# Placing the large SBUF tiles of an fp32r transformer trunk at multiples of 2048 bytes

### What is the reference?

```python
# x: (1, 256, 2048) float32; 2 layers; D_FF = 5632
for layer in range(DEPTH):
    h = rms_norm(x, mix_norm[layer])
    if layer % 2 == 0:      # gated linear recurrence (8 heads) + spatial-gating MLP
        mix = even_mixer(h, w_ab_in, ..., w_ab_out)     # 2048 x 6144 in, 2048 x 2048 out
    else:                   # sliding-window attention, 32 heads on 4 KV heads
        mix = window_attention(h, w_qkv, ..., w_c_out)  # 2048 x 2560 in, 2048 x 2048 out
    x = x + mix
    h = rms_norm(x, ffn_norm[layer])
    g, u = split(h @ w_ffn_in[layer])                   # 2048 x 11264
    x = x + (silu(g) * u) @ w_ffn_out[layer]            # 5632 x 2048
return rms_norm(x, final_norm)
```

### What does the change do?

The first tile now begins at 2048, the next multiple of 2048 that is free, so that `raw`, `w_hi`, `w_lo`, `x`, `xT_hi` and `xT_lo` all do. Behind them 8 KB are kept for `bias` (and what shares its place) and 76 KB for the scratch region, whose tiles lie at multiples of 1 KB from its start. The small tiles, which lay between `xT_lo` and `bias`, come last. No instruction, size or wait differs.

```diff
+LINE = 2048
...
-        place = [nc.sbuf_base + 31 - (nc.sbuf_base + 31) % 32]
+        place = [-(-nc.sbuf_base // LINE) * LINE]
...
         xT_lo = sb("xT_lo", [P, KT, T], F32R)
+        KB = 1024
+        bias_at = place[0]
+        scratch = bias_at + 8 * KB
+        place[0] = scratch + 76 * KB
         consts = sb("consts", [P, N_CONST, P])
...
-        bias_at = place[0]
-        bias = sb("bias", [P, C_KV, 2, 2, P])
-        scratch = place[0]
+        small_end = place[0]
+        bias = sb("bias", [P, C_KV, 2, 2, P], at=bias_at)
         bvn = sb("bvn", [P, 1024], at=bias_at)
-        KB = 1024
```

More of the change, by code:

```diff
@@ L186, in trunk @@
         pT = sb("pT", [P, 4, 4, P], at=r1 + 36 * KB)
-        assert end <= nc.sbuf_usable_end, (end, nc.sbuf_usable_end)
+        assert end == scratch + 76 * KB and small_end <= nc.sbuf_usable_end, (end, small_end, nc.sbuf_usable_end)
         rel_dram = nc.dram_tensor("rel_dram", [C_HEADS, CHUNK, 192], F32, kind="Internal").ap()
```

### What did one profiled run look like?

The page is one execution under the profiler, slowest core; times in us unless marked ns, Lnnn a source line. Parts: engine busy times, 40 slices in busy tenths (PEclk is TensorE's granted clock), DMA queues, the critical chain, the costliest instruction groups (busy, mean ns, idle before and its releaser), DMA issues.

```text
span 2099.6 us, 26580 instructions
## 1 busy us (share of the span) xinstructions
PE 2081.8 (99%) x9578; PEld 1724.5 (82%) x9578; DVE 1242.8 (59%) x1438; ACT 990.7 (47%) x1227; POOL 72.6 (3%) x136
## 2 busy tenths in 40 slices
PE   8999999999999999999999999999999999999998
PEld 6888888888888888888888887888888888888886
DVE  5656777655555655556557477655565655656555
ACT  6745655554444444444445466454443444434443
POOL 0000000100000000000000000100000000000000
PEclk9999999999999999999999999999999999999999
DMA  8755444877666766667655644767666666666662
GB/s 262 229 182 169 161 141 148 257 228 215 201 213 199 226 203 202 210 199 229 203 190 179 193 146 139 227 221 229 211 203 219 201 210 207 206 217 202 204 209 100
DMA packets 215416, 419.33 MB, mean 200 GB/s; under 512 B 15200, under 2 KB 20096, under 8 KB 215232
## 3 DMA queue, kind: packets, MB, share of 16 engines
q1 hardware_dynamic: 202832, 386.97, 57.4%
q0 software_dynamic: 8736, 27.27, 4.6%
q10 hardware_dynamic: 3792, 4.34, 0.8%
HBM read 401.10 MB, written 17.29 MB: 199 GB/s over the span
## 4 chain that ended last, share of the span: by engine, by line
PE 97%; DVE 1%; ACT 1%; DMA 0%; issue 0%; ACTq 0%; SPq 0%
PE ps L1230 93%; PE ps L1337 1%; ACT probs L674 1%; PE ps L1256 0%; PE ps L1537 0%; PE ps L1512 0%; DVE w_lo L746 0%; DMA x<-in_x 0%; DVE probs L1106 0%; PE ps L1373 0%; PE ps L1290 0%; PE ps L1350 0%; PE ps L1310 0%; PE ps L1525 0%; PE ps L1359 0%; PE ps L1297 0%
## 5 line engine op out<-in xcount | busy, mean ns | idle before, releaser
L746 DVE TENSOR_TENSOR w_lo<-raw,w_hi 128x1024 fp32r<-128x1024 f32 x728 | 868.5, 1221 | 534.4 <-ACT w_hi L383 532.8
L383 ACT ACTIVATE w_hi<-raw 128x1024 fp32r<-128x1024 f32 x728 | 758.4, 1059 | 826.4 <-PE ps L1230 593.5
L1230 PE MATMUL ps<-w_hi,xT_hi 128*128 128x512 f32 x1952 | 764.0, 391 | 1.1 <-DVE xT_lo L765 1.1
L1230 PE MATMUL ps<-w_hi,xT_lo 128*128 128x512 f32 x1952 | 761.0, 390 | 0.0
L1230 PE MATMUL ps<-w_lo,xT_hi 128*128 128x512 f32 x1952 | 761.0, 390 | 0.0
L1230 PEld LDWEIGHTS ps<-w_hi,xT_hi 128*128 128x128 f32 x1952 | 367.2, 188 | 77.9 <-DVE xT_lo L765 1.5
L1230 PEld LDWEIGHTS ps<-w_hi,xT_lo 128*128 128x128 f32 x1952 | 367.1, 188 | 76.5
L1230 PEld LDWEIGHTS ps<-w_lo,xT_hi 128*128 128x128 f32 x1952 | 367.3, 188 | 75.3
L1230 PE MATMUL ps<-w_lo,h0T_hi 128*128 128x512 f32 x640 | 252.3, 394 | 0.0
L1230 PE MATMUL ps<-w_hi,h0T_hi 128*128 128x512 f32 x640 | 251.1, 392 | 0.0
L1230 PE MATMUL ps<-w_hi,h0T_lo 128*128 128x512 f32 x640 | 248.6, 388 | 0.0
(11 more groups left out here) (183 smaller groups left out, 1015.2 us busy)
## 6 DMA issues: line engine op xcount, KB each, us to landing
raw<-in_w_ffn_in SPq DMA_DIRECT2D x352, 512.0 KB, 4.5
raw<-in_w_ffn_out SPq DMA_DIRECT2D x176, 512.0 KB, 4.3
raw<-in_w_ab_in SPq DMA_DIRECT2D x96, 512.0 KB, 4.6
raw<-in_w_qkv SPq DMA_DIRECT2D x40, 512.0 KB, 4.4
raw<-in_w_ab_out SPq DMA_DIRECT2D x32, 512.0 KB, 5.0
raw<-in_w_c_out SPq DMA_DIRECT2D x32, 512.0 KB, 4.7
hid_dram<-hid_blk POOLq DMA_DIRECT2D x20, 512.0 KB, 3.3
hid_rows<-hid_dram POOLq DMA_DIRECT2D x80, 128.0 KB, 5.0
```

Source lines behind the costliest of these rows:

```text
L383: act.activation(w_hi[:, s, :], raw[:, s % RAWS, :], ACT.Copy).then_inc(hi_ready, 1)
L746: dve.tensor_tensor(w_lo[:, s, :], raw[:, s % RAWS, :], w_hi[:, s, :], ALU.subtract).then_inc(lo_ready, 1)
L1230: ins = pe.matmul(banks[:, t, :], a[:, k0 + h, ts], w[:, s, h * W:(h + 1) * W], start=first and h == 0 and i == 0, stop=last and h == 1 an ...
```

### What were the times without the change?

| what | value |
|---|---|
| median of 3 runs | 2100.82 us |
| profiled execution, its own time | 2101.38 us |
| its span | 2099.6 us |
| TensorE matmul busy | 2081.8 us (99%), 9578 matmuls |
| TensorE weight load busy | 1724.5 us (82%) |
| VectorE busy | 1242.8 us (59%) |
| ScalarE busy | 990.7 us (47%) |
| DMA | 419.33 MB, mean 200 GB/s |
| share of the chain by engine | PE 97%, DVE 1%, ACT 1% |

### What happened to the run time?

The kernel needs nearly the same time, 0.28% less.

The changed kernel takes 2095.43 us, median of 8 runs (2094.28 to 2096.04), against 2101.25 us for the kernel before in the same comparison (8 runs, 2100.48 to 2101.94): a ratio of 0.9972, 95% interval 0.9961 to 0.9983, 5.8 us less. The profiled span went from 2099.6 to 2094.2 us, the granted clock is 0.999 in both, and both execute 26,580 instructions. The code has three lines more above its main part, so line 1230 of before is line 1233 after, 746 is 749 and 383 is 386.

A forecast was written before the change was run, and what follows sets the result against it. The prediction took TensorE to bound the kernel in the stretches holding most of its time, and only exposed VectorE and ScalarE steps elsewhere to move: 2100.8 - 0.3 = 2100.5 us, between 2092 and 2104 us.

The forecast's parts named there:

- TensorE bounds the kernel where the change acts: Long stretches of line 1230, 687.54 and 687.56 us: TensorE busy throughout, 227.4 ns for each matmul of 512 columns.
- VectorE, ScalarE and the transfers would not matter: Weight-chunk splits of 1221 and 1059 ns fit within 2729 ns of matmuls; some per cent either way goes unnoticed in long stretches.
- The sum: Whole kernel: 2100.8 - 0.3 = 2100.5 us, no measurable change.
- the 0.3 us: Amount subtracted from 2100.8 us; outside the long stretches, exposed VectorE and ScalarE steps could move 2 us either way.
- The matmuls' term: Matmul spacing on TensorE, 227.4 ns in the long stretches, with no change entered in the sum.
- The likeliest case: Whole kernel's time stays within 0.2%, chance 0.67.
- The faster rival: Moving rows cross a 2048-byte boundary; alignment returns 5 ns on each of roughly 8,500 matmuls, about 2058 us; chance 0.17.
- The slower rival: Aligned engine reads and arriving transfers meet more often; 1 ns a matmul gives 2109 us; slower by over 0.2%: 0.12.

### Why was the prediction partly right and partly wrong?

**The main cause.** A matmul here loads 128 x 128 activations as weights, 512 bytes in each partition, while the rows of the streamed weights, 2048 bytes in each, pass through the array. How far the start of the activations lies from the start of those rows, in steps of 512 bytes, sets the spacing of the matmuls, from the start of one to the start of the next, in every layout that was run: 227.0 ns at a distance of 0, 229.2 ns at 64 bytes before (22.00 us for 96) and 233.5 ns at 64 bytes past (22.42 us for 96). Before the change 2,880 of the 8,736 matmuls of 512 columns (those with the transposed hidden blocks h0T and h1T and with the mixers' transposed outputs mixT and mixB) had activations that began 576 bytes past a multiple of 2048, while the rows began 1152 past one, a distance of -576, which is a step of 512 and 64 bytes before. The change brought them to 0, and that is the measured gain of 5.8 us, about 2.0 ns for each. With the scratch region, which holds these activations, moved by 64 bytes in the old kernel and the large tiles left, the kernel took 2094.94 us, the whole gain. With all tiles of the new kernel moved by 64 bytes together it took 2095.34 us: the large tiles off the multiples of 2048, and nothing lost. With the scratch region moved by 64 in the new kernel and the large tiles left it took 2113.76 us.

**TensorE bounds the kernel where the change acts: right.** In 685 us of the first feed-forward loop it was busy throughout, before and after, and its stretch of 3,024 matmuls on the chain that ended last shrank by 2.08 us.

**VectorE, ScalarE and the transfers would not matter: right.** Their steps took 1220 ns (1221 before) and 1059 ns, and the traffic stayed at 209 GB/s. The last stretch of 96 matmuls has almost no traffic, 10 GB/s in the windows view of before, and shows the same 2.2 ns as the loop, so the arriving transfers are not what disturbed the matmuls:

```profile
2063.30:2085.20 21.90, 21.90 (x97) 17.96 (x96) 12.99 (x19) 9.18 (x17) 0.00 (x0) 1.00 0.03 10
```

**The sum: this is the step that failed.** It took the change in the matmuls' own spacing as zero, and the 0.3 us that it did take off, put to exposed steps of other engines, is worked out from no row. The matmuls' term measured 5.8 us. The zero rested on one mean, 227.4 ns over 3,024 matmuls, which mixes those at 227.0 and those at 229. The prediction went on to say that the spacing is the same whatever the other engines do, which was beside the point: the difference lies in the operands, and the stretches of 96 and 192 early on that it compared both use xT. The page of before had it in its groups by operand, 392, 394 and 388 ns for h0T beside 391 to 390 for xT, and the chain had it in two stretches of 96 matmuls, 21.79 us with xT and 22.00 us with h0T and h1T. The likeliest case, no change, so missed a change of 0.28%, while the time of 2095.43 us lay inside the stated range of 2092 to 2104.

**The faster rival: right in its place, wrong in its mechanism.** It named the speed of single matmuls, and put it down to moving rows that cross a 2048-byte boundary, 5 ns on all of the roughly 8,500 matmuls, for 2058 us. Crossing costs nothing that can be measured: with everything in the new kernel moved by 64 bytes the rows cross and the kernel takes 2095.34 us, and before the change the xT matmuls, with rows that began 1152 bytes past a multiple and crossed, already ran at 227.0 ns. It also said that the trace held no aligned matmul of this shape to compare. It held the comparison that mattered, between activations at two distances from the same rows.

**The slower rival** spoke of engines' reads and arriving transfers meeting in the same place more often. The kernel did not get slower, and nothing of the kind was seen in the changed layout. What the change took away needs no other engine's work on the streamed weights either. From 2073 to 2085 us of the kernel before no transfer ran (0 GB/s) and no engine wrote `raw`, `w_hi` or `w_lo` (the last write of `w_lo` ended at 2072.4 us), and still the h1T matmuls there started 228.9 ns apart, against 226.7 ns in the same part after. The two operands whose relative place counts are both read by TensorE; that these two reads collide is a reading of this, and no run shows it.

### What carries over to other kernels?

When TensorE streams matmuls back to back, compare the groups of one shape by their operands, and compare spacings of stretches that differ in one operand alone; a difference of 2 ns in 227 can be a question of layout, and the shift of one region tests it. Here the matmuls were fastest with the loaded operand at the same place as the moving one in steps of 512 bytes, and the absolute multiple of 2048 was not needed. Small tiles laid out ahead of a large region shift all of it, and a distance of 64 bytes the wrong way, in all of these matmuls, cost this kernel 55 us of 2095.

### What did the runs show of the hardware?

- The weight load and the moving rows are not free of each other: with `w_hi` and `w_lo` moved by 64 bytes, `raw` left and all other tiles moved by 512, the kernel went from 2095.43 to 2113.57 us. The Trainium skill ("SBUF — State Buffer", section "Who interferes with whom") gives TensorE two SBUF read ports, one for the moving operand and one for weight loads, and calls them independent. By that, their relative place would not matter. The runs differ, and the measurement decides.
- The cost has a sign: 64 bytes before costs 2.1 to 2.2 ns a matmul, 64 bytes past 6.3 to 6.5 ns, each seen at two different places of the moving rows. Distances of 0 and of -512 cost the same. A repeat every 128 bytes is ruled out, as 64 before and 64 past would then be the same; one every 256 bytes would fit the runs as well as one every 512. No other distance was tried.
- The load itself shows 188 ns in every layout; the extra time stands between loads. Which part of SBUF the two reads share, if it is that, stays open; no run looked below the spacing.
